# Transposes of the middle by DMA instead of TensorE, and the later weights loaded behind the last of them

**Profile.** The page is one execution under the profiler, slowest core; times in us unless marked ns, Lnnn a source line. Parts: engine busy times, 40 slices in busy tenths (PEclk is TensorE's granted clock), DMA queues, the critical chain, the costliest instruction groups (busy, mean ns, idle before and its releaser), DMA issues.

```text
span 732.6 us, 17061 instructions; the slowest of 8 cores (724.7 to 732.6 us)
## 1 busy us (share of the span) xinstructions
PE 673.9 (92%) x5442; PEld 387.9 (53%) x5442; DVE 354.2 (48%) x985; ACT 377.1 (51%) x738; POOL 220.9 (30%) x585
## 2 busy tenths in 40 slices
PE   3969998889999998999999899998999999999997
PEld 1434554456565655656564565554444445666643
DVE  2575776425455554556646566564222233222243
ACT  3456665487677768766766766672332200333200
POOL 2054543613151421424232243344222201222210
PEclk9999999999999999999999999999999999999999
DMA  8947997596140404404040300019910069600024
GB/s 164 171 142 178 207 240 160 108 163 105 20 59 3 58 9 53 60 2 59 3 58 3 66 3 2 1 27 156 207 30 1 1 186 265 196 1 1 1 101 145
DMA packets 40777, 62.50 MB, mean 85 GB/s; under 512 B 19121, under 2 KB 21297, under 8 KB 39922
## 3 DMA queue, kind: packets, MB, share of 16 engines
q0 software_dynamic: 23136, 25.33, 25.1%
q1 hardware_dynamic: 17554, 36.08, 16.0%
HBM read 68.77 MB, written 17.83 MB: 118 GB/s over the span
## 4 chain that ended last, share of the span: by engine, by line
PE 70%; DVE 8%; ACT 7%; issue 7%; DMA 5%; POOL 2%; DVEq 0%; SPq 0%; ACTq 0%; POOLq 0%
PE psall L807 13%; PE psall L1068 8%; PE psall L1074 8%; PE psall L1089 8%; PE psall L1101 8%; PE psall L937 7%; PE psall L835 5%; PE psall L897 4%; PE psall L976 3%; ACT TMP L1204 3%; DMA v_p<-TMP 3%; DMA OAB<-x_p 2%; ACT KVQ L1139 1%; PE psall L879 1%; PE psall L962 1%
## 5 line engine op out<-in xcount | busy, mean ns | idle before, releaser
L1204 ACT ACTIVATE TMP<-psall,consts 128x768 bf16<-128x768 f32 (+2 forms) x204 | 159.7, 831 | 34.3 <-PE psall L879 19.0
L1604 DVE SCALAR_TENSOR_TENSOR TMP<-TMP,psall 128x512 f32<-128x512 f32 (+2 forms) x80 | 47.4, 594 | 115.7 <-PE psall L1089 57.0
L835 PE MATMUL psall<-WA,XNT 128*128 128x512 bf16 (+1 forms) x432 | 95.3, 385 | 5.2 <-DVE XNT L1342 4.4
L807 PE MATMUL psall<-WB,XNT 128*128 128x512 bf16 (+1 forms) x432 | 93.9, 367 | 4.3 <-ACT WA L1250 1.6
L1811 POOL TENSOR_TENSOR KVQ<-TMP 128x512 bf16<-128x512 f32 (+2 forms) x40 | 43.1, 1077 | 148.1 <-DVE TMP L1604 148.1
L937 PE MATMUL psall<-KVQ,TMP 128*128 128x129 bf16 x1088 | 84.8, 221 | 3.2 <-DVE TMP L1553 1.6
L1276 ACT ACTIVATE TMP<-psall,consts 128x512 f32<-128x512 f32 (+2 forms) x40 | 24.6, 615 | 105.2 <-PE psall L1068 75.6
L937 PEld LDWEIGHTS psall<-KVQ,TMP 128*128 128x128 bf16 x1088 | 65.4, 98 | 23.7 <-issue 19.1
L835 PEld LDWEIGHTS psall<-WA,XNT 128*128 128x128 bf16 (+1 forms) x432 | 40.2, 103 | 50.9 <-issue 12.8
L897 PE MATMUL psall<-KVQ 64*128 64x384 bf16 (+2 forms) x408 | 54.2, 310 | 8.4 <-ACT TMP L1204 6.2
L807 PEld LDWEIGHTS psall<-WB,XNT 128*128 128x128 bf16 (+1 forms) x432 | 37.6, 99 | 40.9 <-issue 6.3
(11 more groups left out here) (166 smaller groups left out, 1093.8 us busy)
## 6 DMA issues: line engine op xcount, KB each, us to landing
OAB<-x_p SPq DMA_DIRECT2D x15, 512.0 KB, 10.9
y_p<-KVQ SPq DMA_DIRECT2D x24, 256.0 KB, 2.2
KVQ<-x_p SPq DMA_DIRECT2D x9, 512.0 KB, 5.6
k_p<-TMP SPq DMA_DIRECT2D x16, 256.0 KB, 3.1
v_p<-TMP SPq DMA_DIRECT2D x16, 256.0 KB, 6.5
WB<-w_in POOLq DMA_DIRECT2D x16, 256.0 KB, 8.7
WA<-ck POOLq DMA_DIRECT2D x8, 512.0 KB, 6.0
WA<-cv POOLq DMA_DIRECT2D x8, 512.0 KB, 8.3
```

What stands on the lines that cost most here:

```text
L807: ins = e.matmul(dst, lhsT=XNT[:, kc_, c0:c0 + nt], rhs=Wt[:, kc_, cols], start=(kc_ == 0), stop=(kc_ == 7))
L835: ins = e.matmul(dst, lhsT=XNT[:, c, c0:c0 + nt], rhs=Wt[:, c, cols], start=(c == 0), stop=(c == 7))
L1204: ins = e.activation(out=p[:, 0:768].rearrange("p (c n) -> p c n", c=2)[:, :, c0:nq], in_=two[:, :, c0:nq], func=AF.Exp, bias=btab[:, col: ...
L1604: e.scalar_tensor_tensor(out=u[i][:, 0:n], in0=th[i][:, 0:n], scalar=1.0, in1=banks[4 * half + 2 + m][:, 0:n], op0=ALU.add, op1=ALU.mult). ...
```

**Old kernel.**

| what | value |
|---|---|
| time, median of 3 runs | 728.53 us (728.45 to 731.1) |
| profiled execution, its own time; span of the profiled core | 734.2 us; 732.6 us |
| TensorE, VectorE, ScalarE, GpSimd: busy share of the span | 92%, 48%, 51%, 30% |
| TensorE clock granted, mean of the profiled core | 0.993 |
| chain that ended last: TensorE, VectorE, ScalarE, issue, DMA | 70%, 8%, 7%, 7%, 5% |
| eight transposes of the middle in a row, in the chain (470.57 to 471.35 us) | 0.45 us, 56 ns each |
| first merge gate in the chain; its three products | 495.48 us; 1.73 us each |

**Reference program.**

```python
h = rmsnorm(x, norm_g) @ w_in          # 1024 -> 6144: qa ka va za | qb kb vb zb | ga gb
qa, ka = rmsnorm(qa, qn_g), rmsnorm(ka, kn_g)
# branch A: differential attention, 4 heads, two maps of 64 per head, block-causal, ALiBi;
#           sample frames attend to 4096 cached keys and values and to themselves
oa = einsum(softmax(s[0]) - lam * softmax(s[1]), va)
# branch B: chunkwise retention, 4 heads of 128: intra-chunk scores, state, cross term
ob = (qb @ kb.T * decay) @ vb + (qb * xi) @ state
oa = rmsnorm(oa, subln_g) * (1 - lam_init) * silu(za)
ob = rmsnorm(ob) * silu(zb)
m = sigmoid(ga + b0) * (oa @ w_oa) + sigmoid(gb + b1) * (ob @ w_ob)
y = x + m @ w_out                       # outputs also: k, v and the retention state
```

**Patch.** All transposes of the middle become DMA transposes issued from SyncE's queue: cached keys in two parts of 128x1024 for each group of 512, retention keys with one of 128x512 for each block, gated rows of branch A with one for each unit (a head of up to three blocks), of branch B with one for each block. VectorE writes the gated rows to new buffers (three for A, two for B) that the DMA reads. The gain `gsub`, until now applied when the rows of A were copied out of PSUM, is multiplied into the weights `Woa` by VectorE. The next cached keys are asked for when their transposes have landed. The first output-side weights of the branches (`Woa`, `Wob`, part 0) move to another place and are asked for after the sample attention; the later gate weights, part 1 of `Woa` and `Wob` and the output weights are asked for at the first merge gate, when the last turned rows have landed. The plan drops the steps `ct`, `rt`, `rb`, `oa` and the fillings put off to the merge gates, and reckons 1.5 us of queue and 2.5 us until landing for each DMA.

```diff
-FLOAT_US = 2.0
+TURN_DMA_US = 1.5
+TURN_LANDS_US = 2.5
...
+        if kind == "rk":
+            made["turned_k", b] = on("sp", TURN_DMA_US, product) + TURN_LANDS_US
...
-            base += [("rv", b), ("rt", b), ("rz", b), ("rs", b), ("ru", b)]
+            base += [("rv", b), ("rz", b), ("rs", b), ("ru", b)]
...
-            for u2, j2 in groups[k + 2] if k + 2 < len(groups) else ():
-                if u2[0] == "s" and u2[1] < 8 and j2 == 0:
-                    for i in range(2):
-                        put(("ct", u2[1], i))
+            for ahead, what in ((3, "turn_keys"), (0, "load_keys")):
+                for u2, j2 in groups[k + ahead] if k + ahead < len(groups) else ():
+                    if u2[0] == "s" and u2[1] < 8 and j2 == 0:
+                        self.add(what, u2[1])
...
+    ar = Area(WA[:, 8192:12288])
+    rows_a = [ar.take(384) for _ in range(3)]
+    rows_b = [ar.take(512) for _ in range(2)]
...
# VectorE
         def gated_b(b):
             c0, nt = blk_info(b)
             e.wait_ge(*at("brs", b))
+            if b >= 3:
+                e.wait_ge(*at("obT", b - 2))
...
+            if u in rows_before:
+                e.wait_ge(*at("oaT", rows_before[u]))
...
+        def norm_gain(i):
+            e.wait_ge(*at("w", "oab", 0, i))
+            e.tensor_scalar(out=Woa[i], in0=Woa[i], scalar1=gsub, scalar2=None, op0=ALU.mult
+                            ).then_inc(up("gsub_w", "gsub_w", i), 1)
...
# GpSimd
+        def gated_a(u):
+            if u == "sf":
+                e.wait_ge(*at("s_out"))
+                e.wait_ge(*at("pv_mm", ("s", 7), 3))
+                for i in range(2):
+                    load(("w", "oab", i, 0), (Woa, Wob)[i][0], half_cols((w_oa, w_ob)[i], 0))
...
-        def rz(b, bk):
-            if b == 16:
-                e.wait_ge(*at("rz_mm", 16))
-                load_gate(1)
-                load_gate(2)
-                load_gate(3)
-                for i in range(2):
-                    load(("w", "oab", i, 1), (Woa, Wob)[i][1], half_cols((w_oa, w_ob)[i], 1))
...
             if state["gate"] == 1:
                 e.wait_ge(*at("ro_mm", 16))
-                e.wait_ge(*at("gated_a", normed_order[-1]))
-                e.wait_ge(*at("obT", 15))
+                for u in gated_order[-3:]:
+                    e.wait_ge(*at("oaT", u))
+                for b in (15, 16):
+                    e.wait_ge(*at("obT", b))
+                load_gate(1)
+                for i in range(2):
+                    load(("w", "oab", i, 1), (Woa, Wob)[i][1], half_cols((w_oa, w_ob)[i], 1))
+                load_gate(2)
+                load_gate(3)
                 for i in range(2):
                     load(("w", "out", i), Wout[i], half_cols(w_out, i))
...
# SyncE's queue
+        def turn_keys(g):
+
+            e.wait_ge(*at("kc", g))
+            for i in range(2):
+                if g:
+                    e.wait_ge(*at("s_mm", ("s", g - 1), 2 * i + 1))
+                e.dma_start_transpose(out=kcT[i].rearrange("p b h k -> p (b h) k"),
+                                      in_=kc[:, 2 * i:2 * i + 2, :].rearrange("p b c -> p (b c)")
+                                      ).then_inc(up("kcT%d" % i, "kcT", g, i, by=16), 16)
+
+        def rk(b, bk):
+            nt = blk_info(b)[1]
+            e.wait_ge(*at("khat", b))
+            if b:
+                e.wait_ge(*at("rs_mm", b - 1))
+            e.dma_start_transpose(out=kbT.rearrange("p (h t) -> p h t", h=4)[:, :, 0:nt], in_=khat[0:nt, :]
+                                  ).then_inc(up("kbT", "kbT", b, by=16), 16)
+
+        def gated_a(u):
+            e.wait_ge(*at("gated_a", u))
...
+            e.dma_start_transpose(out=oaT[:, u[2], c0:c0 + 128 * n].rearrange("p (m t) -> p m t", m=n),
+                                  in_=rows_a[rows_slot[u]][:, 0:128 * n]
+                                  ).then_inc(up("oaT%d" % rows_slot[u], "oaT", u, by=16), 16)
+
+        def gated_b(b):
+            c0, nt = blk_info(b)
+            e.wait_ge(*at("gated_b", b))
+            e.dma_start_transpose(out=obT[:, :, c0:c0 + nt], in_=rows_b[b % 2] if b else gate_s[1][0:NS, :]
+                                  ).then_inc(up("obT%d" % (b % 2 if b else 2), "obT", b, by=16), 16)
```

More of the change, by code:

```diff
@@ L152, in __init__ @@
         self.nbank = {"p": 0, "f": 0, "c": 0}
-        self.postponed = []
-        self.behind_gate = []
     def add(self, *step):
@@ L279, in estimate @@
         b, bk = args[0], args[-1]
-        wide = args[1] if kind in ("oa", "rb") else 1
-        product = on("pe", self.PE_US.get(kind, 0.38) * self.part((kind, *args)) * wide, *self.inputs((kind, *args[:-1])), at("bank", bk))
+        product = on("pe", self.PE_US.get(kind, 0.38) * self.part((kind, *args)), *self.inputs((kind, *args[:-1])), at("bank", bk))
         act = self.ACT_US.get(kind)
         if act:
-            product = on("act", act + 0.37 * (wide - 1), product)
+            product = on("act", act, product)
         if kind in ("za", "rz"):
@@ L287, in estimate @@
         elif kind in self.DVE_US:
-            product = on("dve", self.DVE_US[kind] + 0.27 * (wide - 1), product)
+            product = on("dve", self.DVE_US[kind], product)
         made["bank", bk] = product
         made[(kind, *args[:-1])] = product
-        if kind == "ru":
+        if kind == "rk":
+            made["turned_k", b] = on("sp", TURN_DMA_US, product) + TURN_LANDS_US
+        elif kind == "ru":
             made["state", b + 1] = on("pool", 0.65, product)
@@ L294, in estimate @@
             made["root_b", b] = on("pool", ROOT_US, on("dve", 1.0, product))
-    PE_US = {"za": 1.9, "rk": 1.9, "rv": 1.9, "rz": 1.9, "rq": 0.95, "ro": 0.75, "ct": 0.6}
-    ACT_US = {"za": 0.6, "rz": 0.6, "rv": 0.6, "rq": 0.4, "ro": 0.8, "oa": 0.68}
-    DVE_US = {"rk": 0.7, "rt": 0.42, "rs": 0.7, "ru": 0.9, "rb": 0.42, "ct": 0.69}
+    PE_US = {"za": 1.9, "rk": 1.9, "rv": 1.9, "rz": 1.9, "rq": 0.95, "ro": 0.75}
+    ACT_US = {"za": 0.6, "rz": 0.6, "rv": 0.6, "rq": 0.4, "ro": 0.8}
+    DVE_US = {"rk": 0.7, "rs": 0.7, "ru": 0.9}
     @staticmethod
@@ L306, in inputs @@
         kind, b = f[0], f[1]
-        keys = {"rt": [("rk", b)], "rs": [("rt", b), ("rq", (b + 1) // 2, 3)], "ru": [("rv", b), ("rk", b)],
-                "ro": [("rs", b), ("state", b)], "rb": [("gated_b", b + f[-1] - 1)],
-                "oa": [("gated_a", "sf" if b == 0 else ("p", (b + 1) // 3, 3))]}
+        keys = {"rs": [("turned_k", b), ("rq", (b + 1) // 2, 3)], "ru": [("rv", b), ("rk", b)],
+                "ro": [("rs", b), ("state", b)]}
         return [self.made.get(key, 0.0) for key in keys.get(kind, [])]
@@ L364, in middle @@
         whole_fill = sum(cost(f) for f in base) + 17 * self.PE_US["za"]
-        self.clock = {"pe": 0.0, "act": 0.0, "dve": 0.0, "pool": 0.0}
+        self.clock = {"pe": 0.0, "act": 0.0, "dve": 0.0, "pool": 0.0, "sp": 0.0}
         self.made = {}
@@ L368, in middle @@
         filled = stepped = 0.0
-        heads_left = {t: 4 for t in range(len(TILES))}
         def step(*s):
@@ L389, in put @@
                 self.add("load_gates0")
-            if f[0] not in ("oa", "rb", "ct"):
-                filled += cost(f)
+            filled += cost(f)
         def emit(item):
@@ L400, in emit @@
             elif kind == "gated_b":
[L401 to L404, removed]
-            else:
[L406 to L409, removed]
+                self.on("sp", TURN_DMA_US, self.made["gated_b", u])
+            else:
+                self.on("sp", TURN_DMA_US, self.made["gated_a", u])
         def ready(item):
@@ L433, in wait @@
             bk = 6 + self.nbank["f"] % 2
-            late = FLOAT_US if f[0] in ("oa", "rb") else 0.0
-            return max([self.made.get(("bank", bk), 0.0)] + [x + late for x in self.inputs(f)]) - self.clock["pe"]
+            return max([self.made.get(("bank", bk), 0.0)] + self.inputs(f)) - self.clock["pe"]
         def put_next(limit):
@@ L508, in middle @@
         first_gates = [(self.gate_order()[i], i) for i in range(2)]
-        first_of_b = OUT_TILES[self.PASSES[0][0][0]][0]
         while base or floats or later or gates:
[L511 to L514, removed]
             if not put_next(0.1):
@@ L523, in middle @@
                     else:
-                        self.behind_gate, floats = floats, []
+                        put(floats.pop(0))
                 elif not put_next(3.0):
@@ L555, in output @@
             for _ in range(8 * len(tiles)):
[L556 to L559, removed]
                 self.add("gate", *order[n], n % 2)
-                if n == 0:
-                    for f in self.behind_gate:
-                        self.add(*f, self.bank("f"))
                 n += 1
@@ L677, in _write_program @@
     Wgate = [Wz, Wrq, Wrk, Wrv]
-    Woa = [Wv[:, 0:4, :], Wrz[:, 0:4, :]]
-    Wob = [Wv[:, 4:8, :], Wrz[:, 4:8, :]]
-    Wout = [WA[:, i * 4096:(i + 1) * 4096].rearrange("p (k n) -> p k n", k=8) for i in range(2)]
```

(94 more changed lines are left out.)

**Predicted.** The prediction took TensorE as the limit where the change acts (busy 231.99 of 250 us). 728.5 us less 19 off TensorE plus 7 of charges gave 716.5; predicted 717 us, range 704 to 742.

**Outcome.** Change in run time: -1.1%.

The kernel took 721.7 us (720.26 to 721.95, 4 runs), against 729.09 us for the kernel before beside it: a ratio of 0.9887, 95% interval 0.9866 to 0.9909, so 1.1% faster. The profiled execution took 721.95 us, with a span of 720.4 us on the slowest core.

What follows compares the result with a forecast made beforehand.

Steps and rivals of the forecast that it cites:

- 19 us off TensorE: Stages where TensorE is the limit: removing about 330 128x128 transposes shortens them nearly one for one, by 19 us.
- the view of the groups by line: Transposes on TensorE: three source lines have 248 with 19.5 us busy, 79 ns each, so 26 us for about 330.
- the chain of waits: Transposes on TensorE: the other estimate of their cost, 56 ns each, so 18 us for about 330.
- The DMAs land in 3 to 4 us, mostly hidden: Retention blocks: each 128 KB DMA lands in some 3 to 4 us, mostly hidden behind two or three products and attention.
- The way to a slower kernel that was named: Turned keys land 4 us later, TensorE stands 2 us at 17 retention blocks, late weights cost 4: 754.5 us; slower 0.28.
- 1 us for the late weights: Merge gates: second gate group wanted about 19 us in, its load takes 12 us, just in time; charged 1 us.
- 6 us for waits in the middle: Middle: fewer fillings left to cover exponents, and the retention's score product now waits for a DMA; charged 6 us.
- The sum: Whole kernel: 728.5 us before, less 19 us off TensorE, plus 7 us of charges, gives 716.5 us.
- the two charges: Costs set against the gain: 6 us for waits in the middle and 1 us for late weights, 7 us together.

**Why the prediction was right in direction and wrong in its charges.**

The main cause of the measured 1.1%: TensorE, which limits the middle, lost the time of some 330 transposes. With 340 dead transposes put back on TensorE, and all else left as changed, the time rose from 721.7 to 736.9 us, by 15.2 us. About 11 us of the gain were given back, 6.9 us at the gates and 4.2 us or more in the middle.

- *19 us off TensorE.* The mechanism held, and the size is about right. The dead transposes cost 45 ns each, 15 us for the 332 that went; the view of the groups by line (79 ns of busy time for each) was too high, the chain of waits (56 ns) nearer. The stages could lose more: a core that kept full clock throughout took 326.7 us for its middle in place of 344.5 us, and the first gate pass, once it waits for no weights, 87.9 us in place of 92.3 us, 22 us together. That holds changed waits too. One of them the prediction had put at nothing: a copy out of PSUM on ScalarE, which it called no limit, had kept TensorE standing for 1.7 us between the first merge gates.
- *The DMAs land in 3 to 4 us, mostly hidden.* This held, with room to spare: 2.4 us for the retention keys, and TensorE waited for turned retention keys 0.3 us at most on any core. The way to a slower kernel that was named, 2 us of standing at each of 17 retention blocks, did not happen; its 754.5 us lay outside the range that was given.
- *1 us for the late weights.* This is the step that failed, and its size was off by seven: asking for the first of them early, alone, brought 6.9 us (714.83 us). Both durations in that step were right: TensorE came to these weights 18.9 us after the gates began (forecast 19) and the load took 12.4 us (forecast 12). What was wrong was the start: the load was counted from the beginning of the gates, but it stands behind the last turned row, whose unit still had to be summed, normed, gated and turned, and it was issued 12.6 us into the pass. 12.6 + 12.4 is 25.0 us, 6.2 us too late. On top of the wait came the clock: eight products took 3.57 us in place of 1.89.
- *6 us for waits in the middle.* The size came out about right by luck, as the reason was another. The charge was put on exponents that nothing covers, but TensorE's waits for exponents hardly changed (7.5 us in the median of the cores before, 7.9 us after). What grew was the wait for VectorE's sums of a finished attention unit, from 3.7 to 7.4 us, and in two of these waits the clock fell to half: 14.1 us of half clock in the mean of the cores, an estimated cost of half of that, 7 us, where TensorE has work throughout. The kernel before had none in its middle. With VectorE's gated rows moved behind the sums at these two places the kernel took 717.54 us, 4.2 us less, and half clock fell to 8.1 us.
- *The sum.* 728.5 - 19 + 7 was 716.5 us; measured was 721.7 us, within the range given. With the 19 us as they stood, the two charges together should have been about 12 us, not 7: 6.9 us for the late weights, and between 4.2 and 7 us for the middle.

The old place of the loads was no way out: with all gate and branch weights asked for early, as in the kernel before, the kernel took 736.67 us, since a turned row then landed after 28.2 us in place of 2.4 and TensorE stood 20.4 us for it. The Trainium skill, page "DMA: Bandwidth & Descriptors", section "Issuing engines are not separate DMA queues", says that DMAs started by different engines run on the same 16 DMA engines and interleave; this run agrees, with those 28.2 us. The Trainium skill, page "TensorE: Matmul & The Clock Gate", section "HAM oscillation — how this bites in real kernels", says that a wait for a DMA between products can throttle TensorE's clock to half, so that the next products start slow; the trace agrees, with 3.57 us for eight products after the wait of 6.2 us.

**What to carry to other kernels.**

A load that is moved behind an event starts at that event, not at the stage in which it is issued: add the whole chain up to the event (here sums, norm, gate and turning of the last unit, 12.6 us) to the landing time before comparing it with the need. After taking work from the limiting engine, look at the granted clock of the stage, and order the other engines so that what the limiting engine waits for comes first: that brought 4.2 us here. That the missing filling let the clock fall is argued and not shown: the 340 dead transposes, put at other places than the ones taken away, left 10.6 us of half clock in the middle. When transfers that something waits for share the DMA engines with bulk loads, let through first the bulk that the next stage needs first: 1 MB ahead brought 6.9 us, 4 MB ahead cost 15 us.

**What the runs showed of the hardware.**

- A DMA transpose from SBUF to SBUF of 128 KB landed in 2.4 us and one of 256 KB in 3.8 us; issuing one held SyncE's queue for about 1.2 us when the DMA engines were free, and 12.8 us when they were full of loads.
- The granted clock fell to 0.50, 1.2 GHz, for 3 to 7 us at a time in a stage where TensorE was busy over 90% of the time, in or beside waits of 1.4 to 2.0 us with little work around them (at one of them 1.68 us busy of 4).
- The same program, with a wait of the same length (0.36 us for the sums), had the fall at one place on seven cores and not on the eighth.
